# GLA and S5 in one hybrid layer: a new order of small matmuls over the two row halves of the array

**Profiler page.** One profiled execution on the slowest core, in us unless ns is written; L12 is line 12 of the kernel. 1 busy time (PEld: TensorE's weight loads), 2 busy tenths in 40 slices (PEclk: granted clock), 3 DMA queues, 4 the chain that ended last, 5 costly groups with the idle time before them and its releaser, 6 DMA issues.

```text
span 3033.7 us, 41052 instructions
## 1 busy us (share of the span) xinstructions
PE 2929.8 (97%) x16340; PEld 2603.6 (86%) x16340; DVE 1326.7 (44%) x2264; ACT 497.5 (16%) x733; POOL 1171.7 (39%) x917
## 2 busy tenths in 40 slices
PE   5999999899999999999999999998999999999997
PEld 4777877688788888888899999888999999999996
DVE  6745546454433323334713554664544233323234
ACT  3222221321200000001222222223111000000001
POOL 3433332254544444444434332234444444443441
PEclk9999999899999999999999999999999999999998
DMA  3332324522111111113123222443211111111112
GB/s 132 92 115 67 75 96 139 194 80 70 46 49 46 49 48 46 48 48 106 45 69 99 69 69 78 149 151 135 87 49 46 46 49 44 49 46 46 46 46 73
DMA packets 120969, 230.22 MB, mean 76 GB/s; under 512 B 15328, under 2 KB 40688, under 8 KB 120688
## 3 DMA queue, kind: packets, MB, share of 16 engines
q1 hardware_dynamic: 65664, 119.57, 14.0%
q10 hardware_dynamic: 55152, 108.41, 10.8%
HBM read 183.84 MB, written 44.09 MB: 75 GB/s over the span
## 4 chain that ended last, share of the span: by engine, by line
PE 92%; DVE 3%; ACT 2%; ACTq 1%; DMA 1%; issue 1%; DVEq 0%
PE ps L478 28%; PE ps L480 28%; PE ps L479 27%; PE ps L626 2%; PE ps L682 1%; PE ps L681 1%; PE ps L703 1%; PE ps L704 1%; PE ps L692 1%; PE ps L705 0%; DVE f_h L1422 0%; PE ps L530 0%; ACTq L1254 0%; DMA s_constants<-f_m 0%; DVE f_m L1422 0%
## 5 line engine op out<-in xcount | busy, mean ns | idle before, releaser
L460 POOL TENSOR_TENSOR w_hi<-w_raw,zero 128x512 fp32r<-128x512 f32 x456 | 530.4, 1163 | 1750.5 <-PE ps L480 1741.7
L478 PE MATMUL ps<-r_h,w_hi 128*128 128x352 f32 (+1 forms) x2352 | 821.6, 349 | 29.5 <-DVE f_o L1422 14.9
L480 PE MATMUL ps<-r_h,w_lo 128*128 128x352 f32 (+1 forms) x2352 | 818.9, 348 | 0.0
L479 PE MATMUL ps<-r_o,w_hi 128*128 128x352 f32 (+1 forms) x1968 | 681.2, 346 | 0.0
L462 POOL TENSOR_TENSOR w_lo<-w_raw,w_hi 128x512 fp32r<-128x512 f32 x456 | 642.9, 1410 | 64.7
L478 PE MATMUL ps<-r_z,w_hi 128*128 128x352 f32 (+1 forms) x1440 | 521.1, 362 | 16.5 <-DVE f_h L1422 9.4
L480 PE MATMUL ps<-r_z,w_lo 128*128 128x352 f32 (+1 forms) x1440 | 517.4, 359 | 0.0
L478 PEld LDWEIGHTS ps<-r_h,w_hi 128*128 128x128 f32 x2352 | 445.2, 189 | 70.3 <-DVE f_o L1422 16.4
L479 PE MATMUL ps<-r_h,w_hi 128*128 128x512 f32 (+1 forms) x1352 | 502.0, 371 | 0.0
L480 PEld LDWEIGHTS ps<-r_h,w_lo 128*128 128x128 f32 x2352 | 445.1, 189 | 32.5
L479 PE MATMUL ps<-r_m,w_hi 128*128 128x352 f32 (+1 forms) x1240 | 423.0, 341 | 0.0
(11 more groups left out here) (316 smaller groups left out, 2597.8 us busy)
## 6 DMA issues: line engine op xcount, KB each, us to landing
w_raw<-wpack SPq DMA_DIRECT2D x456, 256.0 KB, 2.6
f_z<-s_constants ACTq DMA_DIRECT2D x16, 514.0 KB, 4.1
f_h<-s_constants ACTq DMA_DIRECT2D x16, 514.0 KB, 4.0
gate_s_scratch<-f_m ACTq DMA_DIRECT2D x8, 528.0 KB, 3.4
gate_gla_scratch<-f_m ACTq DMA_DIRECT2D x8, 528.0 KB, 3.5
f_o<-gate_gla_scratch ACTq DMA_DIRECT2D x8, 528.0 KB, 7.4
f_z<-gate_s_scratch ACTq DMA_DIRECT2D x8, 528.0 KB, 14.8
f_o<-xT ACTq DMA_DIRECT2D x4, 1040.0 KB, 8.2
```

The lines of the kernel that those rows point to most:

```text
L460: pool.tensor_tensor(w_hi[:, s, :], raw, zero[:, :].to_broadcast([P, WB]), ALU.subtract)
L478: pe.matmul(out, wh, h, start=first, stop=False)
L479: pe.matmul(out, wh, l, start=False, stop=False)
L480: return pe.matmul(out, wl, h, start=False, stop=last)
```

**Starting point.**

- median of three runs: 3038.79 us
- profiled execution, its own time: 3035.47 us
- its span: 3033.7 us
- TensorE matmul busy: 2929.8 us (97%)
- VectorE, GpSimd, ScalarE busy: 1326.7, 1171.7, 497.5 us
- TensorE in the chain that ended last: 92% of the span
- mean granted clock: 0.985

**Reference program.**

```python
z = rmsnorm(x, g_mix) @ w_in              # u_s5 | q | k | v | r | a_lowrank | gate_s5 | gate_gla
# S5: 32 groups of 16 channels, one 64-dim complex diagonal state each
y5 = Re(C x_t) + d_skip * u,   x_t = Abar x_{t-1} + Bbar u_t
o5 = gelu(y5) * sigmoid(gelu(y5) @ w_s5_glu)
# GLA: 4 heads, dk = 64, dv = 128, a forget gate per key dimension
S_t = diag(alpha_t) S_{t-1} + k_t^T v_t,   o_t = q_t S_t
og = rmsnorm_per_head(o) * silu(r)
m = sigmoid(gate_s5) * (o5 @ w_s5_br) + sigmoid(gate_gla) * (og @ w_gla_br)
x = x + m @ w_out
x = x + relu(rmsnorm(x) @ w_ff1) ** 2 @ w_ff2      # d_ff = 4096
y = rmsnorm(x) * g_final
```

**Change tried.** Only the order of matmuls on TensorE changes; operands, banks and semaphores stay. In `gla_levels` the heads go 0, 1, 2, 3 in place of 0, 2, 1, 3. In `gla_outs` the two heads of a tile t take turns, state parts first and the attention parts after them. In `s5_rows` the two groups take turns in each of the three parts.

```diff
@@ -619,7 +619,7 @@
                 L, n, de = QT if dec else C, half * CHUNKS + c, SIDE[half] + S_DE[c % 2]
                 pe.wait_ge(att_ready, n)
                 for l in levels(dec):
-                    for h in (0, 2, 1, 3):
+                    for h in range(HEADS):
                         rows, t = rows_of(h)
                         col, at = l * 128 + t * (L // 2), de + l * 256 + t * L
                         right = fa[rows, at:at + L].rearrange("p (b two s) -> p b two s", two=2, s=LEVELS[l])[:, :, 1, :]
@@ -668,19 +668,26 @@
                 vt = v_chunk(half, c)
                 if dec:
                     pe.wait_ge(qm_ready, 1)
-                for h in range(HEADS):
-                    rows, t = rows_of(h)
-                    out = ps[0:L, 4 + h % 2, 256 + t * DV:256 + (t + 1) * DV]
-                    slot = SIDE[half] + S_ATT + (2 * (h % 2) + t) * L
-                    if dec:
-                        for s in range(QS):
-                            qm, s0 = SIDE[half] + S_QM + (t * QS + s) * QT, SIDE[half] + S_S0 + (s * 2 + t) * DV
-                            pe.matmul(out, fa[rows, qm:qm + QT], fa[rows, s0:s0 + DV], start=(s == 0), stop=False)
-                    else:
-                        qq = de + DE_Q + t * L
-                        pe.matmul(out, fa[rows, qq:qq + L], gla_s[rows, c % 2, t, :], start=True, stop=False)
-                    last = pe.matmul(out, fa[0:L, slot:slot + L], fa[0:L, vt + h * DV:vt + (h + 1) * DV],
-                                     start=False, stop=True)
+
+                def out(h):
+                    t = h // 2
+                    return ps[0:L, 4 + h % 2, 256 + t * DV:256 + (t + 1) * DV]
+
+
+                for t in range(2):
+                    for s in range(QS if dec else 1):
+                        for h in (2 * t, 2 * t + 1):
+                            rows, _ = rows_of(h)
+                            if dec:
+                                qm, s0 = SIDE[half] + S_QM + (t * QS + s) * QT, SIDE[half] + S_S0 + (s * 2 + t) * DV
+                                pe.matmul(out(h), fa[rows, qm:qm + QT], fa[rows, s0:s0 + DV], start=(s == 0), stop=False)
+                            else:
+                                qq = de + DE_Q + t * L
+                                pe.matmul(out(h), fa[rows, qq:qq + L], gla_s[rows, c % 2, t, :], start=True, stop=False)
+                    for h in (2 * t, 2 * t + 1):
+                        slot = SIDE[half] + S_ATT + (2 * (h % 2) + t) * L
+                        last = pe.matmul(out(h), fa[0:L, slot:slot + L], fa[0:L, vt + h * DV:vt + (h + 1) * DV],
+                                         start=False, stop=True)
                 last.then_inc(o_done, 1)
 
             def s5_in(half, t):
@@ -698,11 +705,17 @@
                 pe.wait_ge(state_ready, half * PAIRS + t + 1)
                 pe.wait_ge(yrow_read, half * PAIRS + max(t - 1, 0))
                 at, st, uc, yc = QKV[half] + C_SLOT[t % CR], E_ST[t % 2], UC[half], YC[half]
+                def out(g):
+                    return ps[:, 2 * (t % 2) + g, 0:yc]
+
+                def rows(g):
+                    return slice(64 * g, 64 * g + 64)
                 for g in range(2):
-                    out, rows = ps[:, 2 * (t % 2) + g, 0:yc], slice(64 * g, 64 * g + 64)
-                    pe.matmul(out, fv(at + C_T + P * g, P), fv(WORK[half] + (t * 2 + g) * uc, yc), start=True, stop=False)
-                    pe.matmul(out, fa[rows, at + C_QR:at + C_QR + P], fa[rows, st:st + yc], start=False, stop=False)
-                    last = pe.matmul(out, fa[rows, at + C_QI:at + C_QI + P], fa[rows, st + yc:st + 2 * yc],
+                    pe.matmul(out(g), fv(at + C_T + P * g, P), fv(WORK[half] + (t * 2 + g) * uc, yc), start=True, stop=False)
+                for g in range(2):
+                    pe.matmul(out(g), fa[rows(g), at + C_QR:at + C_QR + P], fa[rows(g), st:st + yc], start=False, stop=False)
+                for g in range(2):
+                    last = pe.matmul(out(g), fa[rows(g), at + C_QI:at + C_QI + P], fa[rows(g), st + yc:st + 2 * yc],
                                      start=False, stop=True)
                 last.then_inc(yrow_done, 1)
```

**Estimate beforehand.** TensorE was taken to bound the kernel; prompt outputs 16, new tokens 4 and S5 rows 24 us sum to 44 us, with a few us lost 43 us less: 2996 us, range 2982 to 3012.

**Outcome.** The kernel now needs 1.4% less time.

The changed kernel takes 2993.61 us, the median of 4 runs (2992.00 to 2999.21), where the kernel before takes 3037.86 us (4 runs, 3033.01 to 3038.80). The ratio is 0.9864, with a 95% interval of 0.985 to 0.9879: 44 us less.

The account below looks back on a forecast made before the run.

Parts of the forecast that it names:

- That TensorE bounds the kernel and its saving reaches the end: Whole kernel: TensorE is 97% busy, with 92% of the chain of waits its own, so its savings should reach the end.
- a few us: Whole kernel: a few us lost where other engines' scans or buffers end a wait instead; 44 us becomes 43 us less.
- That a change between 64 and 128 rows costs about 0.2 us: Outputs and S5 rows: a matmul takes 0.42 us among alternating shapes, 0.22 us with one shape and one target throughout.
- 0.8 forecast: Outputs of a chunk: 4 changes of shape in place of 8 save 0.8 us.
- 0.4 forecast: S5 rows: two changes of shape less save 0.4 us a pair.
- That neighbours on 64 rows save about 0.2 us more in the outputs: Outputs: independent neighbours on 64 rows save about 0.2 us more, making 1.0 us in each of 16 chunks, 16 us.
- 0.3 to 0.4 was forecast: S5 rows: eight 64-row instructions at 0.06 to 0.07 in place of 0.11 us save 0.3 to 0.4 us a pair.
- 43 us: Whole kernel: the total saving forecast, 44 us with a few us lost, giving 2996 us.
- That nothing in the levels shows a cost or a gain of either change or sameness of rows: Levels: instructions already start 0.057 us apart in an order with both row changes and repeats, so neither shows an effect.
- The small gain forecast (0 to 4 us): Levels: the new order of heads gains little, 0 to 4 us.
- The strongest way to the other side: Levels: lower-to-upper row switches cost 0.2 us, 51 us more, about 3090 us; slower by over 0.2% had chance 0.03.

**Why the prediction was right about the time, and where it misread the levels.**

The main cause of the 44 us is that the change puts the 64-row matmuls of the two row halves next to one another, with no 128-row matmul between them. That does two things of about equal worth. The array changes its shape less often, and the two halves' matmuls run side by side. By the starts of the matmuls, the S5 rows save 26 us, the prompt outputs 19 us, the new tokens 4 us and the levels 1 us, of which some 6 us are lost again. With the order of the changed kernel but the state parts of outputs and S5 all on the lower 64 rows, so that in them only the first can act, the kernel took 3014.56 us, between 3036.8 us for the kernel before, run beside it, and 2993.61 us for the changed one. The Trainium skill, page TensorEngine Tiling (Array Packing), section Key Properties, states both as rules: a change of tiling mode drains TensorE, and separate tiles can load weights and multiply in parallel. The traces agree as far as they go, with 0.2 us for each change of shape (four fewer in a chunk's outputs save 0.77 us, two fewer in an S5 pair 0.38 us), and 0.057 against 0.11 us between instruction starts with both halves and with one.

That TensorE bounds the kernel and its saving reaches the end: right. It was 97% busy before and 96% after. The starts of the matmuls show 50 us less, and the time fell by 44. The prediction had allowed "a few us" for the rest: the S5 matmuls wait 5.6 us for VectorE's scan in place of 1.3. In the profiled execution lower granted clocks cost a few us more, 3.1 us of them in a single chunk. A like fall came in another run in a chunk up to which TensorE's program was that of the kernel before (5.64 us in place of 3.82 for its levels), so such a fall also comes without the change. Ahead of the first chunk, where nothing was changed, the changed kernel's profiled execution took 2.6 us less, at a granted clock of 0.97 in place of 0.94.

That a change between 64 and 128 rows costs about 0.2 us: right. It was read from 0.42 us for a matmul among others of another shape and 0.22 us for one among its like. Grouping alone took 0.77 us off a chunk's outputs (0.8 forecast) and 0.38 us off an S5 pair (0.4 forecast). The rival reading was that adding to the target of the matmul ahead costs the time. With the old sequence of shapes and another target at every step a pair still took 1.68 us in place of 1.29, so it falls.

That neighbours on 64 rows save about 0.2 us more in the outputs: the mechanism was right and the size was half. The runs show 0.43 us a chunk (2.39 us all on the lower rows, 1.96 us on both), since both pairs of heads gain 0.21 us each. In an S5 pair 0.44 us was measured where 0.3 to 0.4 was forecast. That 43 us stood so near to the 44 measured is in part luck, as two sizes were too low and made up for each other: the saving by the starts was 50 us, and not 44, and some 6 us were lost behind it, and not 1.

That nothing in the levels shows a cost or a gain of either change or sameness of rows: the failed step. The small gain forecast (0 to 4 us) came true, 0.05 us a chunk or 0.8 us in all, but not because row halves do not matter there. With every head's level matmuls on the lower rows, levels and diagonal took 9.39 us a chunk in place of 3.77, and the kernel 3139.06 us. Part of that is a lower granted clock; at the full clock the instructions start 0.11 us apart on one half. The spacing of 0.057 us was already that of two streams running side by side; the old order 0, 2, 1, 3 had them, too. There the first four level instructions of the program are all on the lower half, where they would start 0.11 us apart; in the kernel before, the trace of the second chunk has the first two 0.013 us apart. The row that was taken as the price of one stream was the price of two, because the engine starts a matmul on the free half ahead of some that stand before it. The trace of the kernel without the turns shows it in S5: the second group's first state matmul starts (by 484.31 us) before the first group's second one (484.40 us), which precedes it in the program.

So strict turns were not what paid. With them taken back and only the grouping kept, the kernel took 2997.96 us (2987.87 to 3000.41), and the changed one 2993.61 us (2992.00 to 2999.21): these ranges overlap. The trace shows where turns do count, in the long runs of the new tokens: 7.5 us for all their outputs without them, 4.8 with them. On packing, the Trainium skill, page TensorE: Matmul & The Clock Gate, section Part 3: Packing small matmuls — row/col tiling, says that matmuls start and end in program order. The trace of the kernel without the turns shows starts in another order, and the measurement decides.

The strongest way to the other side, a switch between upper and lower rows as dear as a change of shape, 0.2 us (3090 us in all), did not come: four state instructions on both halves take 0.42 us where two on one half took 0.42.

**What to carry to other kernels.**

Where small matmuls of 64 rows stand among ones of 128 rows, group them by shape: here each change of shape cost 0.2 us, and matmuls of the two row halves that stood within a few places of each other ran side by side whether or not they took strict turns. Take turns by hand only where a long run on one half comes before the run on the other (sixteen instructions each: 3.2 us without, 1.9 us with turns). In all these runs neighbours on the two halves wrote different PSUM banks; the same bank was not tried. Before a spacing in a trace is taken as the price of one matmul, ask how many run at once; moving all of them to one row half tells.

**What the runs showed of the hardware.**

- TensorE starts matmuls out of program order when a row half is free. With the first and the second state matmul of the lower half and then the two of the upper half in the program, the first ones of both halves (four instructions) had started by 484.31 us, and the second ones only at 484.40 us. Over sixteen instructions of one half it overlapped only the last three: 3.2 us for 32 instructions, where all on one half take 3.6 us and full turns 1.9 us. How far ahead it looks in other mixes was not tried.
- The gain from both halves was the same at the two widths seen: with 64 moving columns and 128 weight columns 0.057 against 0.11 us, with 128 moving and 32 weight columns 1.86 us for 32 instructions against 3.6 us.
- The granted clock fell in the levels when they ran on one row half. In the second chunk it was 1.00 at first, then, after a run of f32 matmuls on 64 rows one at a time, 0.65 on average and 0.50 (the 1.2 GHz level) at the end, and the dense matmuls behind them started at the lower clock. It fell in all sixteen chunks. With the same outputs and S5 rows on the lower half, but the levels on both halves, it was 1.00 in all sixteen. The mean clocks of the two kernels were 0.960 to 0.962 and 0.983 to 0.986, so a slower order cost time twice.
